# Delta rule's inverse: transposes first, then both products of a level, then one filler in place of two

**Trace summary.** How to read it: one execution, slowest core, us unless ns; L and a number is a source line. 1 busy time by engine, 2 the same in 40 slices (tenths; PEclk the granted TensorE clock), 3 DMA queues, 4 the chain that set the end, 5 groups by cost and what they waited for, 6 DMA issues and landing times.

```text
span 1168.3 us, 16603 instructions
## 1 busy us (share of the span) xinstructions
PE 1145.7 (98%) x6669; PEld 994.5 (85%) x6669; DVE 819.4 (70%) x1042; ACT 625.9 (54%) x782; POOL 154.1 (13%) x137
## 2 busy tenths in 40 slices
PE   8999999999999999999999999999999999999997
PEld 8988888888889888888889999889988768888775
DVE  6467876666964788666697953597267677568987
ACT  5474633433565454434456744774476326457763
POOL 8600310000410022000032040003110000000000
PEclk9999999999999999999999999999999999999999
DMA  9824565655465446655534331443156308669990
GB/s 267 192 72 144 163 229 186 198 187 192 124 202 181 135 153 221 213 180 182 195 118 167 134 108 56 156 150 123 59 176 218 129 10 279 217 217 331 360 351 36
DMA packets 138477, 204.74 MB, mean 175 GB/s; under 512 B 14131, under 2 KB 97810, under 8 KB 138402
## 3 DMA queue, kind: packets, MB, share of 16 engines
q1 hardware_dynamic: 136178, 195.79, 51.4%
q0 software_dynamic: 2224, 7.90, 2.0%
HBM read 202.63 MB, written 1.05 MB: 174 GB/s over the span
## 4 chain that ended last, share of the span: by engine, by line
PE 80%; DVE 8%; DMA 4%; ACT 3%; SPq 3%; issue 1%; DVEq 0%; ACTq 0%
PE PS L448 20%; PE PS L453 14%; PE PS L676 11%; PE PS L488 9%; PE PS L646 8%; DVE w_lo L1553 3%; PE PS L1334 2%; ACT w_hi L2277 2%; DMA ring<-in_expert_w_up 2%; PE PS L592 2%; SPq L2964 2%; PE PS L1347 2%; DVE st L1582 1%; PE PS L1259 1%; DVE res L1580 1%; DMA ring<-in_a_w_in 1%
## 5 line engine op out<-in xcount | busy, mean ns | idle before, releaser
L1553 DVE TENSOR_TENSOR w_lo<-ring,w_hi 128x2048 fp32r<-128x2048 f32 x170 | 402.0, 2372 | 132.4 <-ACT w_hi L2277 130.1
L2277 ACT ACTIVATE w_hi<-ring 128x2048 fp32r<-128x2048 f32 x169 | 322.9, 1914 | 167.3 <-PE PS L453 108.5
L448 PE MATMUL PS<-w_hi,o_hi 128*128 128x512 f32 x340 | 133.3, 392 | 1.5 <-DVE o_lo L1821 1.1
L448 PE MATMUL PS<-w_hi,o_lo 128*128 128x512 f32 x340 | 132.8, 390 | 0.0
L2289 ACT ACTIVATE AR<-PS 128x512 f32<-128x512 f32 x100 | 55.7, 597 | 94.9 <-PE PS L1334 38.1
L488 PE MATMUL PS<-x_both,w_hi 128*128 128x512 f32 x448 | 106.1, 389 | 0.0
L488 PEld LDWEIGHTS PS<-x_both,w_hi 128*128 128x128 f32 x448 | 84.1, 188 | 17.5
L453 PE MATMUL PS<-w_lo,o_hi 128*128 128x512 f32 x340 | 85.6, 389 | 0.0
L453 PE MATMUL PS<-x_both,w_lo 128*128 128x256 f32 x656 | 85.4, 283 | 0.2 <-DVE w_lo L1691 0.2
L453 PEld LDWEIGHTS PS<-x_both,w_lo 128*128 128x128 f32 x656 | 83.4, 191 | 2.5 <-DVE w_lo L1691 0.4
L676 PE MATMUL PS<-w_hi,x_both 128*128 128x512 f32 x320 | 84.5, 400 | 0.2 <-DVE x_both L2080 0.2
(11 more groups left out here) (504 smaller groups left out, 1993.3 us busy)
## 6 DMA issues: line engine op xcount, KB each, us to landing
ring<-in_mlp_w SPq DMA_DIRECT2D x64, 1024.0 KB, 5.4
ring<-in_w_in SPq DMA_DIRECT2D x32, 1024.0 KB, 6.6
ring<-in_c_w_in SPq DMA_DIRECT2D x12, 1024.0 KB, 5.3
ring<-in_expert_w_gate SPq DMA_DIRECT2D x24, 512.0 KB, 5.0
ring<-in_expert_w_up SPq DMA_DIRECT2D x24, 512.0 KB, 6.3
ring<-in_expert_w_down SPq DMA_DIRECT2D x11, 1024.0 KB, 7.2
ring_e<-in_expert_w_down SPq DMA_DIRECT2D x5, 1024.0 KB, 7.2
ring<-in_a_w_in SPq DMA_DIRECT2D x4, 1024.0 KB, 8.5
```

Of the source, the lines that this page charges most:

```text
L448: mm(out, a, b, start=first and i == 0, stop=False, skip_group_check=True)
L1553: v.tensor_tensor(w_lo[:, m % PARTS], ring_at(index[split[m]]), w_hi[:, m % PARTS].bitcast(F32), ALU.subtract)\
L2277: a(w_hi[:, m % PARTS], ring_at(index[split[m]]), ACT.Copy).then_inc(S("hi_split"), 1)
```

**Old kernel.**

| what | before |
|---|---|
| time, median of 3 runs (range) | 1170.54 us (1170.41 to 1172.81) |
| profiled execution: own time / span | 1170.01 / 1168.3 us |
| TensorE busy (matmul) | 1145.7 us, 98% |
| VectorE busy | 819.4 us, 70% |
| ScalarE busy | 625.9 us, 54% |
| GpSimd busy | 154.1 us, 13% |
| 666.3 to 708.0 us: TensorE / VectorE / ScalarE / GpSimd busy | 41.60 / 21.53 / 21.60 / 15.89 of 41.70 us |

**Computes.**

```python
def gated_delta_rule(q, k, v, g, beta):
    ...
    a_mat = jnp.where(strict, jnp.einsum("bnhtk,bnhsk->bnhts", k_beta, k) * decay, 0.0) \
        + jnp.eye(DN_CHUNK, dtype=q.dtype)
    solve = functools.partial(lax.linalg.triangular_solve, left_side=True, lower=True,
                              unit_diagonal=True)
    u = solve(a_mat, v_beta)
    w = solve(a_mat, k_beta * jnp.exp(g_cum)[..., None])
    ...
```

**Modification.** In each level TensorE now makes the two transposes `Rt` first, then the two products `Yl`, and then at once the two products `Tl`. The filler of 4 steps between `Yl`/`Rt` and `Tl` is gone, and the one after `Tl` has 8 steps in place of 4 (4 at level 2, which had none after `Tl`). The wait for the previous level's `s_Ti` moves to the transposes, the wait for the masked matrix stays with `Yl`. ScalarE copies `Rt` before `Yl`.

```diff
@@ TensorE's list
                         if l == 1:
                             pe.wait_ge(S("first_level"), hb * TT + t + 1)
                         else:
+                            read_out(pe, ("Tl", hb, l - 1, t))
+                        each_turned(("Rt", hb, l, t), s_Ti, t)
+                    if l == 1:
+                        turn[0] += 2
+                    for t in range(TT):
+                        if l > 1:
                             pe.wait_ge(S("level_mask"), (hb * (LEVELS - 2) + l - 2) * TT + t + 1)
-                            read_out(pe, ("Tl", hb, l - 1, t))
                         ps = claim(pe, ("Yl", hb, l, t), nxt(0, 6))
                         for h in range(4):
                             ins = mm(ps[:, h * P:(h + 1) * P], s_Bl[:, t, h, :], s_Ti[:, t, h, :], start=True, stop=True)
                         close(ins, ("Yl", hb, l, t))
-                    if l == 1:
-                        turn[0] += 2
-                    for t in range(TT):
-                        each_turned(("Rt", hb, l, t), s_Ti, t)
-                    advance(fill, 4)
                     for t in range(TT):
                         read_out(pe, ("Yl", hb, l, t))
                         read_out(pe, ("Rt", hb, l, t))
@@
                         for t in range(TT):
                             head_transposes("vt", hb, t, s_v)
-                    else:
-                        advance(fill, 4)
+                    advance(fill, 4 if l == 2 else 8)
@@ ScalarE's list
                 for l in range(1, LEVELS):
                     for t in range(TT):
+                        copy(("Rt", hb, l, t), flat(s_R[:, t]))
+                    for t in range(TT):
                         copy(("Yl", hb, l, t), flat(s_Y[:, t]))
-                    for t in range(TT):
-                        copy(("Rt", hb, l, t), flat(s_R[:, t]))
                     keep_filled(("Yl", hb, l, TT - 1))
```

**Forecast.** The prediction took TensorE to bound the kernel; 2.8 us lost in level 1 plus 0.4 in levels 2 to 6 minus 0.8 for saved switches made 2.4 us later, 1172.9 us, 8 times in 10 between 1171.2 and 1174.5.

**After the run.** The kernel needs nearly the same time, 0.33% more.

| what | before | changed |
|---|---|---|
| time, median of 7 runs (range) | 1171.12 us (1170.07 to 1172.81) | 1174.94 us (1172.91 to 1176.74) |
| profiled execution: own time / span | 1170.01 / 1168.3 us | 1175.93 / 1174.2 us |

The ratio is 1.0033, 95% interval 1.0024 to 1.0042: the change makes the kernel 3.8 us slower.

A forecast was written before the change was run, and what follows sets the result against it.

The forecast's parts named there:

- TensorE bounds the stage, no work is added: Through the six levels TensorE runs almost without a gap; its waits and switches set the time, with no work added or removed.
- Level 1 loses its cover, 2.8 us: Level 1, both blocks: second product still starts near 674.63 us, filler's 1.45 us comes after; twice 1.4 us lost.
- ScalarE's copies just fit in levels 2 to 6, 0 to 0.1 us each, 0.4 in all: Levels 2 to 6: the 0.6 us copy fits under the second tile's 0.9 us product; 0.4 us lost in all.
- One filler in place of two saves a switch, 0.8 us in all: Levels 3 to 6, both blocks: one joined filler saves a switch of about 0.1 us each, 0.8 us gained.
- The sum: All on TensorE's path: 2.8 + 0.4 - 0.8 = 2.4 us later.
- The way to the other side: ScalarE's level 1 split and copies come earlier, or a later wait absorbs the delay; only saved switches count: 1169.7 us.

**Why the prediction was right in kind and too small.**

The main cause of the measured loss (1171.12 to 1174.94 us, 3.8 us) is that level 1 of both blocks lost the filler that hid ScalarE's late copies: TensorE waits 1.47 and 1.58 us there, and the level takes 9.06 us in place of 7.64 and 7.72, 2.76 us together. With this filler put back in level 1 alone the kernel took 1171.61 us; with level 1 alone changed, 1174.05; with ScalarE's table load and two activations moved behind the copies, 1170.65. The kernel before was at 1170.90 beside these three.

- **TensorE bounds the stage, no work is added.** Right. TensorE's instructions are the same, the granted clock is 1.00 in both kernels, and the two blocks are 3.4 us longer.
- **Level 1 loses its cover, 2.8 us.** Right, in size too: 2.76 us. The forecast that the second product would start at the same time as before came true: 674.68 us against 674.63, because ScalarE's table load (1.28 us), two activations (1.16) and weight split (1.89) end when they end, whatever TensorE does meanwhile. TensorE can't take the filler first: it stands behind the product in its list. The Trainium skill says the same in "TensorE: Matmul & The Clock Gate", section "Step-by-step: what each phase is for": only weight loads are pulled ahead, products stay in program order. The trace agrees: the filler, which the kernel before ran from 672.86 us, starts at 676.49, after the product that waited.
- **ScalarE's copies just fit in levels 2 to 6, 0 to 0.1 us each, 0.4 in all.** Right in kind, a little too small: they miss by 0.06 us. In level 5 the copy of the first products' first tile ends at 703.51 us, the second product's first weight load, which waits for it, begins at 703.56, and the second product takes 1.77 us from start to start in place of 1.71. Ten levels got 0.06 to 0.07 us longer, 0.66 us in all. With transposes first and the filler left between the products, level 5 took 7.21 us (7.22 before).
- **One filler in place of two saves a switch, 0.8 us in all.** This is the step that failed: the term should have been nothing. The forecast read 0.1 us a switch from the filler's row alone (six products 1.63 us behind narrow ones, 1.53 among wide ones), and the joined filler is indeed 0.08 us shorter (2.94 to 2.86). But the same switch makes the row of the narrow group ahead of it shorter by as much: the first wide product starts 0.03 us after the last transpose in place of 0.11, and its successor 0.32 later in place of 0.23. With the switch gone the transposes take 0.87 us in place of 0.79, and the saving is taken back. Where the forecast had the ten levels 0.4 us shorter in sum, they got 0.66 longer.
- **The sum.** 2.76 + 0.66 = 3.42 us, against 2.4 forecast; the medians differ by 3.8. The time, 1174.94 us, lies 2.0 above the forecast of 1172.9 and 0.44 above its range. Of the 2.0, the two terms make 1.0; 0.6 come from the time started from (the kernel before was at 1170.54 in the three runs that the forecast had and at 1171.12 in seven); 0.4 lie outside the two blocks and have no cause shown. The failed step alone would have left the time inside the range. That the change would be slower by over 0.2% was the likelier side, at 0.53.
- **The way to the other side** (ScalarE's work of level 1 comes earlier, or a later wait absorbs the delay) did not happen by itself: ScalarE's copies began at 673.07 us against 672.98, and no later wait took the 3.4 us back. But its first half is real: made by hand, by moving the table load and the two activations behind the copies, it brings the changed order to 0.9997 of before (0.9987 to 1.0007), no loss and no gain that can be told.

**What to carry to other kernels.**

Filler between two dependent groups is worth what the other engine still has to do at that place, and that differs from one round of a loop to the next. Here five of six levels could do without it but for 0.06 us each, and the first could not, since ScalarE came to it with 4.3 us of other work. Before you move cover out of a loop, read the helper engine's list at the first round; and if the helper is late there, reorder its list first. And before you count a switch between two kinds of instructions as a cost, add up the rows on both sides of it: what one group seems to pay, its neighbour may seem to save.

**What the hardware showed that was not expected.**

How long a group of narrow products seems to take, from its start to the start of the next, depends on what stands behind it. Sixteen 128x128 products take 1.70 us when filler follows and 1.78 when transposes or other such products follow; eight transposes take 0.79 and 0.87. This is no gain: the first wide product of the filler starts 0.03 us after the last narrow one, and its successor 0.32 later in place of 0.23, so what the narrow row lacks stands in the filler's row. Added up, a joint of a narrow and a wide group takes 0.35 us where 0.34 would be without it. Why the wide product starts early was not looked into.

The table load ahead of ScalarE's activations takes 1.28 us, and from the end of the copy before it (668.91 us) to the start of the first activation (670.22) there are 1.31 us. The Trainium skill, "ScalarE: Activation LUTs", section "What ACT_TABLE_LOAD costs", gives about 1283 ns for the load and adds a drain of about 1380 ns; the load agrees, and no drain of that length shows here.
